# Four queries, their scores and four picks placed in the first gathered head of an encoder block

## What was changed

The first gathered head now has queries 2 to 7 on TensorE instead of 2 and 3, with the scores 2 to 6, and four of the 16 picks in its slots 11, 12, 14 and 15. The picking of head 1's own experts (`top_experts(1)`) stood ahead of head 0 and is now in three parts in its slots 5 to 7, before those picks. Head 1 has the other 12 picks in its slots 0 to 11, the queries 8 to 23, and `decode(2)` in two halves in slots 12 and 13. Head 2 has no query any more, and the dense u products for the first pairs (`hid` in parts) begin at position 34 instead of 40.

```diff
-HID_FROM, HID_TO = 2 * TOPK + 8, GATES_BY * TOPK
+HID_FROM, HID_TO = 2 * TOPK + 2, GATES_BY * TOPK
...
@@ ScalarE @@
-            gates(1)
             row_weight(0, 0)
             row_weight(0, 1)
             rms(2)
+            row_weight(0, 2)
             root(1)
             root(2)
-            row_weight(0, 2)
-            row_weight(0, 3)
+            for s in (3, 4, 5):
+                row_weight(0, s)
             normed(1)
             normed(2)
-            for s in (4, 5, 6):
+            for s in (6, 7, 8):
                 row_weight(0, s)
+            gates(1)
             queries(2)
-            row_weight(0, 7)
+            row_weight(0, 9)
             scores(2)
-            for s in (8, 9, 10):
-                row_weight(0, s)
-            queries(3)
+            row_weight(0, 10)
             row_weight(0, 11)
-            scores(3)
-            for s in range(12, TOPK):
-                row_weight(0, s)
+            for n in (3, 4):
+                queries(n)
+                scores(n)
+            row_weight(0, 12)
+            queries(5)
+            row_weight(0, 13)
+            scores(5)
+            row_weight(0, 14)
+            queries(6)
+            scores(6)
+            row_weight(0, 15)
+            queries(7)
...
                     if g == 1:
-                        if s:
-                            scores(3 + s)
-                        if s == 12:
+                        scores(7 + s)
+                        if s == 8:
                             normed(3)
-                        queries(4 + s)
-                        if s == 14:
+                        queries(8 + s)
+                        if s == 11:
                             picked_gates(2)
...
@@ VectorE @@
-            top_experts(1)
...
-                    if (g, s) == (0, 1):
+                    if (g, s) == (0, 2):
                         residual(2)
+                    if (g, s) == (0, 3):
                         rms(2)
-                    if (g, s) == (0, 3):
+                    if (g, s) == (0, 4):
                         normed(1)
                         normed(2)
+                    if g == 0 and s in (5, 6, 7):
+                        top_experts(1, s - 5)
+                    if g == 0 and s in (11, 12, 14, 15):
+                        pick(*PICKS[(11, 12, 14, 15).index(s)])
...
                     if g == 1:
-                        pick(*PICKS[s])
+                        if s < 12:
+                            pick(*PICKS[4 + s])
+                        if s in (12, 13):
+                            decode(2, s - 12, s - 11)
                         if s == 13:
-                            decode(2)
+                            pick_gates(2)
                         if s == 15:
-                            pick_gates(2)
                             picked_t(2)
...
@@ TensorE @@
             query(2)
-            score(2)
-            query(3)
-            score(3)
+            for n in range(3, 8):
+                query(n)
+                score(n - 1)
...
                     if g == 1:
-                        if s:
-                            score(3 + s)
-                        if s == 12:
+                        score(7 + s)
+                        if s == 8:
                             normed(3, 16)
-                        query(4 + s)
-                    if g == 2:
-                        if s < 5:
-                            score(19 + s)
-                        if s < 4:
-                            query(20 + s)
...
-                    if (g, s) == (1, 15):
+                    if (g, s) == (1, 14):
                         pe.wait_ge(sem("h_sum"), T)
                         pick_tp(2)
```

More of the change, by code:

```diff
@@ L1271, in _ @@
                     if g == 1:
-                        if s:
-                            scores(3 + s)
-                        if s == 12:
+                        scores(7 + s)
+                        if s == 8:
                             normed(3)
-                        queries(4 + s)
-                        if s == 14:
+                        queries(8 + s)
+                        if s == 11:
                             picked_gates(2)
-                    if g == 2:
-                        if s < 5:
-                            scores(19 + s)
-                        if s < 4:
-                            queries(20 + s)
-                        if s == 3:
+                        if s == 13:
                             picked_gates(1)
+                    if (g, s) == (2, 0):
+                        scores(23)
                     if 2 <= g < 4:
@@ L1783, in _ @@
                     if g == 1:
-                        if s:
-                            score(3 + s)
-                        if s == 12:
+                        score(7 + s)
+                        if s == 8:
                             normed(3, 16)
-                        query(4 + s)
-                    if g == 2:
-                        if s < 5:
-                            score(19 + s)
-                        if s < 4:
-                            query(20 + s)
-                        if s == 12:
-                            pe.wait_ge(sem("q"), len(QUERIES))
-                            pick_tp(1)
+                        query(8 + s)
+                    if (g, s) == (2, 0):
+                        score(23)
+                    if (g, s) == (2, 12):
+                        pe.wait_ge(sem("q"), len(QUERIES))
+                        pick_tp(1)
                     if 2 <= g < 4:
```

## What the kernel has to compute

```python
q = (xt @ w_q).reshape(T, PEER_HEADS, 2, PEER_HALF)
scores = jnp.einsum('thpd,hpnd->thpn', q, sub_keys)
s_top, i_top = lax.top_k(scores, 16)
cand = s_top[:, :, 0, :, None] + s_top[:, :, 1, None, :]
f_s, f_i = lax.top_k(cand.reshape(T, 8, 256), 16)      # experts and gates from these
hid = gelu(einsum('td,ted->te', xc, u_tab[ec]))
out = einsum('te,ted->td', gates * hid, v_tab[ec])
```

## Where the time went without the edit

| what | value |
|---|---|
| median of three runs | 1813.07 us (1811.97 to 1816.04) |
| the profiled execution, its own time | 1813.73 us |
| its span in the profile | 1811.9 us |
| TensorE busy | 1651.4 us, 91% |
| VectorE busy | 1186.1 us, 65% |
| ScalarE busy | 504.4 us, 28% |
| TensorE share of the chain that ended last | 74% |
| mean DMA rate | 250 GB/s |

### One profiled run, no edit

How to read it: one execution, slowest core, us unless ns; L and a number is a source line. 1 busy time by engine, 2 the same in 40 slices (tenths; PEclk the granted TensorE clock), 3 DMA queues, 4 the chain that set the end, 5 groups by cost and what they waited for, 6 DMA issues and landing times.

```text
span 1811.9 us, 20351 instructions
## 1 busy us (share of the span) xinstructions
PE 1651.4 (91%) x6986; PEld 1127.5 (62%) x6986; DVE 1186.1 (65%) x2718; ACT 504.4 (28%) x1217; POOL 423.1 (23%) x400
## 2 busy tenths in 40 slices
PE   6999799998895996787689999999999999999994
PEld 3444577788554785656566666666666666666651
DVE  4633443533476889878987767667666666675766
ACT  3214122222122222588752212122111211211212
POOL 0000645435012111012222222222222222222221
PEclk9999899999997998999899999999999999999997
DMA  9000000003249443368689999999999999999996
GB/s 336 1 1 1 1 1 1 1 1 148 73 166 367 140 140 120 136 255 303 237 325 411 404 410 388 367 394 379 394 392 366 396 383 394 398 358 389 386 360 272
DMA packets 80551, 452.74 MB, mean 250 GB/s; under 512 B 7360, under 2 KB 12736, under 8 KB 38976
## 3 DMA queue, kind: packets, MB, share of 16 engines
q0 software_dynamic: 36992, 268.46, 38.6%
q1 hardware_dynamic: 43456, 182.98, 26.0%
HBM read 440.92 MB, written 10.49 MB: 249 GB/s over the span
## 4 chain that ended last, share of the span: by engine, by line
PE 74%; DVE 14%; DMA 3%; issue 3%; ACT 2%; POOL 2%; DVEq 1%; ACTq 0%; SPq 0%; POOLq 0%
PE PS L1734 23%; PE PS L1748 23%; PE PS L764 5%; DMA R<-in_uv_rows,SMALL 3%; PE PS L909 3%; PE PS L917 2%; PE PS L1719 2%; PE PS L921 2%; DVE R L1512 2%; PE PS L1677 2%; DVE H L1538 2%; DVE R L1501 2%; PE PS L1712 2%; PE PS L790 2%; PE PS L774 1%
## 5 line engine op out<-in xcount | busy, mean ns | idle before, releaser
L1123 POOL DMA_INDIRECT R<-in_uv_rows,SMALL x256 | 279.6, 1092 | 1065.4 <-DVE H L1538 779.3
L1734 PE MATMUL PS<-MIXT,R 128*128 128x256 f32 x2048 | 458.6, 381 | 0.0
L1748 PE MATMUL PS<-R,R1B 128*128 128x512 f32 x1024 | 452.5, 595 | 4.2 <-DMA R<-in_peer_v 4.2
L1734 PEld LDWEIGHTS PS<-MIXT,R 128*128 128x128 f32 x2048 | 389.4, 191 | 77.8 <-issue 28.7
L1748 PEld LDWEIGHTS PS<-R,R1B 128*128 128x128 f32 x1024 | 195.6, 191 | 225.8 <-issue 217.4
L1538 DVE SCALAR_TENSOR_TENSOR H<-R,SMALL,H 128x1024 f32<-128x1024 f32 x224 | 286.6, 1279 | 3.6 <-ACT SMALL L1130 3.5
L1177 ACT ACTIVATE SMALL<-SMALL 128x1 f32<-128x1 f32 x256 | 52.0, 203 | 779.7 <-DVE SMALL L1512 779.6
L1512 DVE CUSTOM_DVE_ANT_1 R<-R,MIXT 128x1024 f32<-128x1024 f32 x128 | 156.2, 1221 | 55.1 <-DMA R<-in_uv_rows,SMALL 54.5
L1512 DVE CUSTOM_DVE_ANT_0 R<-R,R1B 128x1024 f32<-128x1024 f32 x128 | 156.4, 1222 | 53.8 <-DMA R<-in_uv_rows,SMALL 51.8
L1552 DVE TENSOR_TENSOR R1B<-MIXT,R1A 128x256 f32<-128x256 f32 x64 | 27.2, 425 | 168.0 <-PE PS L1748 154.7
L1712 PE MATMUL PS<-R 128*128 128x128 f32 x512 | 76.5, 299 | 40.9 <-DVE R L1505 28.2
(11 more groups left out here) (272 smaller groups left out, 1952.8 us busy)
## 6 DMA issues: line engine op xcount, KB each, us to landing
R<-in_u_keys SPq DMA_DIRECT2D x64, 1024.0 KB, 9.5
R<-in_peer_v SPq DMA_DIRECT2D x64, 1024.0 KB, 8.8
R1A<-in_peer_wq SPq DMA_DIRECT2D x2, 4096.0 KB, 24.8
g_spill<-R1A SPq DMA_DIRECT2D x2, 4096.0 KB, 17.3
CONST<-g_spill SPq DMA_DIRECT2D x16, 512.0 KB, 11.6
R1A<-in_w_in SPq DMA_DIRECT2D x4, 1152.0 KB, 10.3
R1A<-in_w_out SPq DMA_DIRECT2D x2, 2048.0 KB, 10.2
R<-in_uv_rows,SMALL POOLq DMA_INDIRECT x256, 9.0
```

The costliest lines, as they stand in the source:

```text
L1123: pool.indirect_dma_start(ROW[r % RN], None, uv_rows, bass.IndirectOffsetOnAxis(ap=EXPERT[g % 3][:, s:s + 1], axis=0)) \
L1734: ins = mm(PS[:, 4 + n % 4, 2 * P * i:2 * P * (i + 1)], u[:, i, k, :], N2TD[:, k, :], start=k == 0, stop=k == KD - 1)
L1748: ins = mm(PS[:, 2 * c + half, :], w[:, i, c, :], vd[:, i, 512 * half:512 * half + 512], start=False, stop=n == PAIRS - 1 and i == 1)
```

## A guess before measuring

The prediction took TensorE's sweep to set the end, its start set by heads 0 to 3, with head 1 bound by VectorE. Terms 7 + 3 + 2 - 2.5, about 9 us, gave 1804 us, 8 times in 10 between 1796 and 1811.

## Timing with the edit

The edit saved 0.67% of the run time.

The changed kernel took 1803.94 us (median of five runs, 1800.9 to 1805.35); the kernel before took 1816.04 us beside it (1811.97 to 1818.4). The ratio is 0.9933 with a 95% interval of 0.992 to 0.9947, so it is faster by some 12 us (10 to 15). The span of the profiled execution fell from 1811.9 to 1799.9 us.

A forecast was written before the change was run, and what follows sets the result against it.

The forecast's parts named there:

- The sweep sets the end: TensorE's 64 pairs from 926.7 us: 882 us together, untouched by the change, so time moves as the sweep's start moves.
- Four picks shorten head 1 by 21.8 us and cost head 0 as much, less the idle time they fill: VectorE, heads 0 and 1: picks of about 5.45 us leave head 1; the gain is only head 0's idle time filled.
- The first dot comes 4 to 5 us sooner: Start of head 0: with head 1's experts no longer ahead, the first dot starts once its row lands, 4 to 5 us sooner.
- 7 us from heads 0 and 1, by idle time that is filled: VectorE in head 0 waits 13.4 us for gathered rows; moved work fills idle time, 7 us gained in heads 0 and 1.
- The experts' move: Head 1's experts, 9.8 us of VectorE work, leave the place ahead of head 0 and fall among its waits for rows.
- Head 2: 3 us from the queries that left it, 2 us from the u products: Head 2: losing four queries and five scores gains 3 us; earlier, thinner hid parts give perhaps 2 us.
- 2 to 3 us lost for the transposes at the end of head 1: Last slots of head 1: no pick covers TensorE's transposes, 2 to 3 us lost.
- The strongest way to the other side: Head 0's late slots each wait some 4 us for ScalarE's weights, head 2 gains nothing: near 1820 us; slower given 0.09.

## Afterwards

### Why the prediction was right, and where its steps were not

**The main cause of the gain.** The kernel is faster because VectorE idles less before the sweep of TensorE (the 64 pairs of dense products): the sweep started at 915.45 instead of 926.74 us, 11.3 of the 12.0 us by which the profiled span fell, and its pairs took as long as before. Two pieces of the change work as one: six queries before head 1 instead of two, five of them 7 us of TensorE each, and four picks in head 0 (a pick is VectorE's search for the best 16 of one head of a dense tile, 5.45 us). The picks give VectorE work while ScalarE, which runs its list in order, stands at the copies behind those queries and cannot give the weights that VectorE's sums need. With only the picking of head 1's own experts moved back ahead of head 0, the kernel still had a ratio of 0.9961 to the kernel before, and the stretch from the residual of tile 1 to the first dot of head 4 took 404.7 us, where the kernel before took 411.9 and the changed one 401.8. So 7.2 of these 10.1 us come with the rest of the change, the queries and picks among it, 3.7 of them in heads 0 and 1. The picks are what makes the early queries pay: with the picks put back into head 1, and with them the decode and the gates that follow, the kernel took 1823.3 us, a ratio of 1.0038 instead of 0.9933, and VectorE waited 14.9 us for weights in three waits.

**The whole.** Forecast were 1804 us and about 9 us gained (the terms, 7 + 3 + 2 - 2.5, give 9.5); measured were 1803.94 us and, in the profile, 12.0 us. These are 1.2 us in the stretch before the changed work, 5.8 us in heads 0 and 1, 4.0 us in head 2, 0.3 us in head 3 and 0.8 us behind it. That the forecast time was met to 0.1 us is luck: the median before was 1813.07 us when the forecast was made and 1816.04 us in the runs beside the changed kernel, 3 us more, and the gain was some 3 us more as well.

**The sweep sets the end.** Right. Its pairs kept 6.91 and 6.87 us.

**Four picks shorten head 1 by 21.8 us and cost head 0 as much, less the idle time they fill.** The sizes were right. Head 0, from its first dot to head 1's, went from 59.1 to 80.9 us, 21.8 more, although 31.3 us of work moved in (the picks and 9.5 us of picking head 1's experts): 9.5 us fell into idle time. Head 1 went from 141.0 to 121.0 us, 20.0 less. With the first dot 7.5 us sooner after tile 1's residual the sum is 7.5 - 21.8 + 20.0 = 5.7 us, 5.8 unrounded.

**The first dot comes 4 to 5 us sooner.** This was too small. It came 7.5 us sooner, since the row landed 1.9 us after VectorE was free.

**7 us from heads 0 and 1, by idle time that is filled.** The waits for gathered rows fell by 5.9 us, 13.4 to 7.5. But this step failed in its account, which left out what the change adds: the early queries have a price, put at nothing in the sum. With the new order of queries, weights and copies, and VectorE's picks and experts as before, heads 0 and 1 took 10.8 us longer than in the kernel before. From that kernel on, the picks in head 0 took 14.5 us off and the experts' move 2.0 us: 10.8 - 14.5 - 2.0 is -5.8 us on the unrounded marks. The parts are not independent: in the kernel without picks in head 0 the experts' move took off 0.8 us. The forecast reached nearly the same size by a shorter road: less the 2.5 us for transposes it had 4.5 us.

**The experts' move.** The forecast rested most of the 7 us on it (head 1's own experts picked inside head 0 and not ahead of it). With the picks in head 0 it is worth 2.0 us, and added alone to the kernel before it gave a ratio of 0.9999 (0.9988 to 1.001): VectorE arrived 3.1 us too early at a residual and 4.8 us too early at a weight. In the changed kernel, where the residual, the norms and ScalarE's weights stand a slot further along, these two waits are 0.8 and 1.0 us. That this shift is what makes the move pay fits the rows, but it was not run by itself.

**Head 2: 3 us from the queries that left it, 2 us from the u products.** The sum, 5, was near the measured 4.0 us, but the 3 us for the queries failed (and of its five scores four left head 2, not five). With the u products (TensorE's first dense products) beginning six slots later again, head 2 took 106.0 us; with the four queries back in it as well, 104.6 us, not more. The u products' earlier start is worth 1.5 to 3 us by these kernels, not clear of the 1.3 and 1.8 us by which kernels with the same calls in head 2 differ. A third part was in no term of the forecast: the exponentials of tile 1's gates needed two table loads of ScalarE in head 2 of the kernel before. ScalarE's timeline of the kernel before:

```profile
761.45 1.28 ACT L1130 ACT_TABLE_LOAD   x1
762.74 0.31 ACT L1130 ACTIVATE R<-R 128x128 f32<-128x128 f32 x1
767.27 1.28 ACT L1177 ACT_TABLE_LOAD   x1
```

and VectorE's timeline of the same kernel, beside them:

```profile
766.19 1.12 DVE L1501 TENSOR_SCALAR R<-CONST,SMALL 128x128 f32<-128x128 f32 x4 [2.53 <-PE PS L1712]
```

In the changed kernel they come in slot 13 of head 1, under VectorE's decode, and slot 4 of head 2, which had this wait, takes 4.9 us instead of 6.6. Its wait in VectorE's timeline after:

```profile
758.76 1.12 DVE L1505 TENSOR_SCALAR R<-CONST,SMALL 128x128 f32<-128x128 f32 x4 [0.90 <-PE PS L1722]
```

All eight kernels agree: the four with these exponentials in head 2 (the two with all picks in head 1 are among them) wait 2.0 to 2.5 us in that slot, the four with them in head 1 wait 0.6 to 1.0 us. So about 1.6 us of the 4.0 come from this move. How the rest divides stays open.

**2 to 3 us lost for the transposes at the end of head 1.** Right: VectorE waited 3.5 us for them instead of 0.7, 2.8 us more.

**The strongest way to the other side.** It was a real mechanism: each late slot of head 0 waits some 4 us for ScalarE's weights behind 7 us queries, and the kernel ends near 1820 us. Without the picks in head 0 the three such waits were 6.6, 3.3 and 5.0 us and the kernel took 1823.3 us. In the changed kernel ScalarE waits about as long, 6.9 and 6.2 us before two of the copies:

```profile
574.97 0.39 ACT L1130 ACTIVATE R1B<-PS 128x256 f32<-128x256 f32 x1 [6.89 <-PE PS L1700]
590.57 0.66 ACT L1130 ACTIVATE R<-PS 128x256 f32<-128x256 f32 x2 [6.20 <-PE PS L1700]
```

But VectorE is in picks of 5.45 us for most of that time, so its waits for weights from 515 to 600 us are 1.5 us in all. The forecast had put the picks down as neutral and the queries as a risk; they are one piece.

### What to carry to other kernels

- When an engine runs its list in order, a copy that waits for a long matmul holds every later small result, here a weight that VectorE needs in each slot. Either the copy stands behind those results, or the engine that needs them gets independent work of about the matmul's length at that place: four pieces of 5.45 us took 15 us of such waits away.
- Price each part of a rearrangement with the others taken away: the same early queries cost 10.8 us without the picks, and the experts' move was worth nothing when added alone to the kernel before, 2.0 us beside the rest of the change.
- An earlier start of one engine is worth only as much as the next item in its list is ready; look at what it meets next.

### What was not expected of the hardware

The stretch before the first changed work, the same work in all eight kernels, ended at 511.4 to 516.7 us. The mean granted clock of TensorE from 200 to 300 us goes roughly with it: 0.95 of full speed in the kernels that end it at 511.4, 511.8, 512.6 and 512.7 us, 0.91 in the two that end it at 516.2 and 516.7. The two kernels between do not keep the order: 0.92 at 513.9 and 0.94 at 514.3. These are the rows of that stretch by windows, of the changed kernel and of the one with the picks back (window, its length, busy us of TensorE, its weight loads, VectorE, ScalarE and GpSimd with instructions, then granted clock, DMA share and GB/s):

```profile
200.00:300.00 100.00, 94.12 (x581) 71.95 (x580) 45.04 (x111) 28.23 (x55) 57.68 (x48) 0.95 0.00 1
```

```profile
200.00:300.00 100.00, 94.32 (x554) 71.48 (x553) 44.27 (x109) 27.66 (x54) 55.44 (x46) 0.91 0.00 1
```

Up to 5 us between two profiled executions can so come from work that neither kernel changed; why the clock differs there was not found. That is why the parts are compared from a mark behind it: the kernel with the picks back is 22.4 us longer in span than the changed one, but 17.0 us from the mark to head 4.
